# Row-sum matmuls of three RMS norms: one squared tile at a time in place of batches of four

### What does this kernel compute?

```python
def rms_norm(x, g):
    xf = x.astype(jnp.float32)
    y = xf * lax.rsqrt(jnp.mean(xf * xf, axis=-1, keepdims=True) + EPS)
    return (y * g.astype(jnp.float32)).astype(x.dtype)

# first block
x = x + merged @ w_out[l]
h2 = rms_norm(x, norm2[l])
x = x + jnp.square(jax.nn.relu(h2 @ w_up[l])) @ w_down[l]
...
return rms_norm(x, final_norm)              # then even_mixer: p = x @ w_in

# second block, odd mixer
p = x @ w_in
cq = p[..., :MLA_Q_RANK]                    # 768 features
ckv = p[..., MLA_Q_RANK:MLA_Q_RANK + MLA_KV_RANK]
q = (rms_norm_2(cq, q_norm_g) @ w_q_b)
kv = (rms_norm_2(ckv, kv_norm_g) @ w_kv_b)
```

### What does the change do?

The fractional place at which TensorE takes up a square's sums was the same for four tiles in a row, that of the fourth (`k | 3` is the last number of k's group of four). Now each tile has its own: one sub and a half after the sub that produced it. The last tile of each group keeps its place. In the two norms between GEMMs (`rms_between`) three batches of four become twelve single insertions each; in the query norm a batch of four and one of two become six. The number of matmuls, squares and semaphore steps is the same. The two lines on `multiplied` and `kept` are joined into one, in the same order.

```diff
 def rms_between(core, g, name, before, g_vec, in_place):
     tail, head, a, b, kinds = behind(core, g, name, before, g=g_vec, in_place=in_place, eps=1e-6)
-    squares = [Square(k, WHOLE, 0, tail - EDGE + k, tail - EDGE + (k | 3) + 1.5) for k in range(EDGE)]
+    squares = [Square(k, WHOLE, 0, tail - EDGE + k, tail - EDGE + k + 1.5) for k in range(EDGE)]
     for h, first in enumerate((tail, tail + EDGE)):
-        squares += [Square(EDGE + i, HALVES[h], h, first + i, first + (i | 3) + (1.5 if first + (i | 3) < b else 2.5))
-                    for i in range(EDGE)]
+        squares += [Square(EDGE + i, HALVES[h], h, first + i, first + i + (1.5 if first + i < b else 2.5)) for i in range(EDGE)]
...
-        self.multiplied = Span(core.sig("a_multiplied"), sum(len(self.groups(r)) for r in range(self.PAIRS)))
-        self.kept = Span(core.sig("a_kept"), self.PAIRS)
+        self.multiplied, self.kept = Span(core.sig("a_multiplied"), sum(len(self.groups(r)) for r in range(self.PAIRS))), Span(core.sig("a_kept"), self.PAIRS)
...
-    q_norm = Norm(core, tile_of(o), 6, [Square(k, WHOLE, 0, there[k], there[min(k | 3, 5)] + 1.5) for k in range(6)],
+    q_norm = Norm(core, tile_of(o), 6, [Square(k, WHOLE, 0, there[k], there[k] + 1.5) for k in range(6)],
```

### What did one profiled run look like?

The page is one execution under the profiler, slowest core; times in us unless marked ns, Lnnn a source line. Parts: engine busy times, 40 slices in busy tenths (PEclk is TensorE's granted clock), DMA queues, the critical chain, the costliest instruction groups (busy, mean ns, idle before and its releaser), DMA issues. The chain is left out here.

```text
span 2140.8 us, 34365 instructions
## 1 busy us (share of the span) xinstructions
PE 2097.3 (98%) x13883; PEld 1757.1 (82%) x13883; DVE 1180.6 (55%) x2031; ACT 899.8 (42%) x1574; POOL 504.1 (24%) x488
## 2 busy tenths in 40 slices
PE   8999999999999999999999999999999999999998
PEld 7877678988888897867878899899876678899887
DVE  5244546454343455557667678485555646576335
ACT  5454562333232335235444245243566634344231
POOL 4000000100000010211337456382432118363000
PEclk9999999999999999999999999999999999999999
DMA  5312233233333323210023323334342113334321
GB/s 170 98 50 69 60 88 100 70 109 99 98 95 92 99 83 87 79 32 2 3 63 85 112 82 100 99 99 118 79 100 65 51 51 93 94 95 143 99 89 60
DMA packets 341530, 179.64 MB, mean 84 GB/s; under 512 B 44342, under 2 KB 332260, under 8 KB 341372
## 3 DMA queue, kind: packets, MB, share of 16 engines
q1 hardware_dynamic: 339052, 171.54, 28.6%
q0 software_dynamic: 2320, 5.89, 1.0%
HBM read 172.40 MB, written 2.11 MB: 82 GB/s over the span
## 5 line engine op out<-in xcount | busy, mean ns | idle before, releaser
L602 PE MATMUL bank<-act_hi,w_hi 128*128 128x512 f32 (+1 forms) x1568 | 580.5, 370 | 9.5 <-DVE act_lo L1375 2.4
L585 DVE TENSOR_TENSOR w_lo<-w,w_hi 128x1024 fp32r<-128x1024 f32 (+2 forms) x314 | 406.0, 1295 | 317.7 <-ACT w_hi L577 317.3
L604 PE MATMUL bank<-act_hi,w_lo 128*128 128x512 f32 (+1 forms) x1568 | 560.7, 358 | 0.0
L603 PE MATMUL bank<-act_lo,w_hi 128*128 128x512 f32 (+1 forms) x1568 | 560.2, 357 | 0.0
L577 ACT ACTIVATE w_hi<-w 128x1024 fp32r<-128x1024 f32 (+2 forms) x315 | 316.6, 1013 | 294.1 <-PE bank L604 258.8
L602 PEld LDWEIGHTS bank<-act_hi,w_hi 128*128 128x128 f32 x1568 | 296.5, 189 | 63.6 <-issue 16.6
L604 PEld LDWEIGHTS bank<-act_hi,w_lo 128*128 128x128 f32 x1568 | 296.3, 189 | 44.4
L603 PEld LDWEIGHTS bank<-act_lo,w_hi 128*128 128x128 f32 x1568 | 297.0, 189 | 38.0 <-issue 0.7
L602 PE MATMUL bank<-hid_hi,w_hi 128*128 128x512 f32 (+1 forms) x672 | 248.5, 370 | 0.0
L604 PE MATMUL bank<-hid_hi,w_lo 128*128 128x512 f32 (+1 forms) x672 | 247.9, 369 | 0.0
L603 PE MATMUL bank<-hid_lo,w_hi 128*128 128x512 f32 (+1 forms) x672 | 247.9, 369 | 0.0
(11 more groups left out here) (543 smaller groups left out, 3537.3 us busy)
## 6 DMA issues: line engine op xcount, KB each, us to landing
w<-in_ffn_w_gate_up SPq DMA_DIRECT2D x76, 512.0 KB, 3.9
w<-in_w_in SPq DMA_DIRECT2D x41, 512.0 KB, 3.9
w<-in_w_up SPq DMA_DIRECT2D x32, 512.0 KB, 4.1
w<-in_w_down SPq DMA_DIRECT2D x32, 512.0 KB, 3.8
w<-in_ffn_w_down SPq DMA_DIRECT2D x32, 512.0 KB, 4.1
w<-in_even_w_in SPq DMA_DIRECT2D x28, 512.0 KB, 3.8
w<-in_ffn_w_down SPq DMA_DIRECT2D x16, 384.0 KB, 3.5
seven_w<-in_ffn_w_gate_up SPq DMA_DIRECT2D x24, 256.0 KB, 3.2
```

The lines of the kernel that those rows point to most:

```text
L585: last = e.tensor_tensor(w_lo[:, at], src, w_hi[:, at].bitcast(F32), ALU.subtract)
L602: e.matmul(s.acc, *first, start=(k == 0), stop=False)
L603: e.matmul(s.acc, *second, start=False, stop=False)
L604: last = e.matmul(s.acc, *third, start=False, stop=(k == kt - 1))
```

### How long did it take before?

| | |
|---|---|
| median of 3 runs | 2142.23 us (2142.12 to 2142.62) |
| the profiled execution's own time | 2142.62 us |
| its span in the profile | 2140.8 us |
| granted TensorE clock, mean | 0.997 |
| PE (TensorE matmul) busy | 2097.3 us, 98% |
| PEld (weight load) busy | 1757.1 us, 82% |
| DVE (VectorE) busy | 1180.6 us, 55% |
| ACT (ScalarE) busy | 899.8 us, 42% |
| POOL (GpSimd) busy | 504.1 us, 24% |

### Did it help?

The kernel now needs 0.52% more time.

The change took 2153.91 us (median of 4 executions, 2153.57 to 2155.74) against 2142.43 us of before (2142.12 to 2143.81): ratio 1.0052, 95% interval 1.004 to 1.0064. It is slower. The profiled execution took 2152.26 us, with a span of 2150.5 us against 2140.8, +9.7 us, at a granted clock of 0.998 against 0.997. TensorE's busy time rose from 2097.3 to 2103.7 us, the other engines' moved by less than 3 us: nothing was added to them.

A forecast was written before the change was run, and what follows sets the result against it. TensorE, busy for 98% of the span, was taken to bound the kernel. Terms 5.4 + 1.55 + 1.9 = 8.9 us, taken as 8.5, gave 2150.7 us, with 2146.8 to 2153.5 in 8 cases of 10.

The forecast's parts named there:

- Direction and mechanism: Whole kernel: TensorE's stream moves the end; splitting one batch of four costs 1.0 us; slower with chance 0.86.
- The late square: Query norm, second tile: TensorE asks before ScalarE has written the square and stands still about 1.9 us.
- The whole term of the query norm: Query norm: +1.0 us for its batch of four, +0.55 for its fifth tile, +1.9 for the second tile's wait; 3.45 together.
- The wait that hides one break: Last half tile before each head: the break falls into an existing 1.2 us wait for act_lo, saving about 0.9 us.
- The two norms between GEMMs: Both RMS norms between GEMMs: six batches split cost +6.0 us, less about 0.9, plus 0.3 for squares; 5.4 in all.
- the 0.3 us for squares that come just in time: Both RMS norms between GEMMs: squares that come just in time add +0.3 us.
- The discount: Later waits may hide a little, so the sum of 8.9 us was taken as 8.5.
- The range: Whole kernel's time: 2146.8 to 2153.5 us in 8 cases of 10, around 2150.7.

### Why the change is slower, and where the prediction missed

The main cause: TensorE is busy for 98% of the span, and the change cuts batches of narrow fp32 row-sum matmuls into single insertions between the GEMM's matmuls. Each further break (one insertion more for the same row-sums) costs about 0.32 us of TensorE's time even where no square is waited for: with the batches cut apart near their old places, 21 more breaks and nothing asked for early, the kernel's stream fell 6.0 us behind in the trace (+4.8 us timed). The change has one break more, at the fifth query tile, 0.56 us. The rest, about 3.5 us, comes from asking for squares early: 1.8 us at the second query tile, 0.37 us at the fourth full-width tile of each of the two norms between GEMMs (0.30 of it a wait), and 0.15 us at each of three half-width insertions per norm, whose square lands just as it is asked for. Together that is about 10.0 us, and the trace shows 3.25, 3.25 and 3.50 us at the three norms.

Point by point:

- **Direction and mechanism: right.** The prediction said that TensorE's stream sets the end, that each further break costs about 0.33 us, and that the kernel comes out slower. Cut apart without early requests, a batch of four 128-column tiles cost 0.97 us more and a batch of half-width tiles 0.98, against 1.0 forecast.
- **The late square: right.** A standstill of about 1.9 us was forecast at the second query tile, whose square ScalarE writes late. It was 1.76 us. With that tile summed beside the third, the query norm cost 1.37 us in place of 3.50. The whole term of the query norm, 3.45 us, measured 3.50; with the query norm alone changed the kernel was 3.1 us slower when timed.
- **The wait that hides one break: right, and a little too small.** TensorE waited 1.2 us for act_lo, the low part of the next GEMM's operand, before that GEMM; the break placed ahead of it was to vanish in it, for 0.9 us in the two norms together. The wait shrank from 1.2 to 0.6 us at each of them, by as much as the insertion there cost (0.59).
- **The two norms between GEMMs: too small, and this is the step that failed.** 5.4 us were forecast for both and the trace shows 6.5; changed alone they were timed at +6.5. The term mis-sized is the 0.3 us for squares that come just in time, for which no row was given: it measured 1.6 us, 0.8 at each norm. Two places make it up. The fourth full-width tile keeps its place in the stream; but in the batch the first three tiles' sums ran ahead of it, and in that time its square was finished. Alone, it is asked for earlier: TensorE waits 0.30 us, and the insertion costs 0.92 us and not 0.55. And the first three insertions of the second half, whose squares ScalarE writes behind a weight split, cost 0.59 us each and not 0.44. A smaller part is that an insertion between 512-column matmuls costs 0.56 to 0.59 us, against 0.55 between 256-column ones.
- **The discount: open. The range: too narrow above.** The prediction took 0.4 us off for later waits that would hide something. One later wait, for mla_q, is 0.7 and 0.8 us in the two traces of the change and 1.2 before; but it lay between 0.7 and 1.6 us over seven traces and was 1.2 with the query norm alone changed, so this gain is not shown to be the change's. The top of the range, 2153.5 us, left 2.8 us above the forecast; the median came 0.4 us above it. The traces account for +9.7 us, the two parts timed alone for 9.6, and timed again the change was 9.4 us slower, at 2152.95 us within the range; by these, some 2 us of the first timing's 11.5 are probably scatter. They seem to lie in before: 14 executions of the change, the four timed first among them, have a median of 2153.7 us, while before took 2142.4 us in its four and 2144.3 and 2143.6 us in the two later timings. So it is partly bad luck that the first median lies outside the range, but not that the term for squares was too small. Executions of before on one chip lay between 2141.40 and 2147.49 us, twelve times the spread of the three from which the prediction started.

Where the time of a break goes is seen at its two edges, in the traces of TensorE's weight loads (PEld) of the changed kernel: a row-sum of 128x32 blocks, and the spreading of the root, which is fp32 too but uses whole 128x128 blocks.

```profile
390.27 0.19 PEld L604 LDWEIGHTS bank<-act_hi,w_lo 128*128 128x128 f32 x1
390.59 0.16 PEld L1326 LDWEIGHTS bank<-norm_squares,ones 128*32 128x32 f32 x8
390.84 0.19 PEld L602 LDWEIGHTS bank<-act_hi,w_hi 128*128 128x128 f32 x1
...
404.83 0.19 PEld L604 LDWEIGHTS bank<-act_hi,w_lo 128*128 128x128 f32 x1
404.95 0.98 PEld L1332 LDWEIGHTS bank<-norm_stat,pick_pair_head 128*128 128x128 f32 x8
405.85 0.19 PEld L602 LDWEIGHTS bank<-act_hi,w_hi 128*128 128x128 f32 x1
```

```profile
390.60 0.32 PE L1326 MATMUL bank<-norm_squares,ones 128*32 128x64 f32 x8
390.85 0.38 PE L602 MATMUL bank<-act_hi,w_hi 128*128 128x256 f32 x1
391.07 0.28 PE L603 MATMUL bank<-act_lo,w_hi 128*128 128x256 f32 x1
...
405.07 1.00 PE L1332 MATMUL bank<-norm_stat,pick_pair_head 128*128 128x64 f32 x8
405.88 0.36 PE L602 MATMUL bank<-act_hi,w_hi 128*128 128x256 f32 x1
406.08 0.28 PE L603 MATMUL bank<-act_lo,w_hi 128*128 128x256 f32 x1
```

On the way in the two kinds differ. The whole-block load starts 0.12 us after the load before it, one GEMM step, and 0.12 us ahead of its own matmul: it runs under the GEMM. The narrow load starts 0.32 us after the one before, and only 0.01 us ahead of its matmul. On the way out they hardly differ: the GEMM's first load is 0.01 us ahead of its matmul behind the narrow kind (390.84, 390.85) and 0.03 us behind the whole-block kind (405.85, 405.88), and its first matmul takes 0.22 us and 0.20 us in place of 0.12. So each edge of a row-sum insertion has a load that is not hidden behind running matmuls and costs about 0.1 us, in a batch once and with singles four times; in this comparison only the one on the way in is peculiar to the 32-column blocks. The Trainium skill, "TensorEngine Tiling (Array Packing)", section Key Properties, says that changing the tiling mode drains TensorE. The trace agrees on the way in; on the way out it does not tell the change of mode from the end of any run of these short fp32 matmuls. That the shape is the reason on the way in was read from the two kinds of fp32 matmul, not tried: no kernel with the sums in whole blocks was run.

### What carries over to other kernels?

On an engine that is busy all the time, moving work earlier gains nothing if the one who needs its result (here VectorE, which starts on the root only when the last tile of the half is summed) gets it no sooner; what counts is how often the stream is broken. Keep small matmuls such as these in batches, and price a break by its edges: the step from the last matmul ahead to the first, and the first one behind. Before advancing a wait, look up in the trace when the awaited result is written, for the last of a batch too: its neighbours' work gave it time.

### What was not expected of the hardware?

- One more excursion from the GEMM's 128x128 blocks to fp32 matmuls in 128x32 blocks and back cost 0.32 us, though the same number of matmuls was issued; a whole-block fp32 matmul in the same stream followed its predecessor at the GEMM's own step of 0.12 us, but the GEMM's first step behind these was 0.20 us as well.
- Three executions of before within 0.5 us (2142.12 to 2142.62) did not show the kernel's scatter: 18 later ones, all on one chip, spread over 6.1 us. In the recurrence at 955 to 980 us the granted clock was 0.86, 0.93 or 1.00 by execution, and about 1 us was lost or gained there.
